# Spatial bias moved from a TensorE matmul to a GpSimd multiply and a VectorE add

**Profile.** One profiled execution on the slowest core, in us unless ns is written; L12 is line 12 of the kernel. 1 busy time (PEld: TensorE's weight loads), 2 busy tenths in 40 slices (PEclk: granted clock), 3 DMA queues, 4 the chain that ended last, 5 costly groups with the idle time before them and its releaser, 6 DMA issues.

```text
span 3260.5 us, 50561 instructions; the slowest of 8 cores (3250.2 to 3260.5 us)
## 1 busy us (share of the span) xinstructions
PE 3083.2 (95%) x16384; PEld 1489.9 (46%) x16384; DVE 1810.7 (56%) x3654; ACT 1015.7 (31%) x1584; POOL 577.3 (18%) x868
## 2 busy tenths in 40 slices
PE   3888999999999999999999999999999999999997
PEld 1343444444444444444444444444444444444453
DVE  3155465564647546465564646556475464646645
ACT  1222333323333332332323323332333323323331
POOL 1012022130201202012130211303012130211302
PEclk9989999999999999999999999999999999999999
DMA  7998444544435444444544445444354544445433
GB/s 178 213 226 224 169 149 155 188 170 157 163 141 188 174 166 161 154 165 155 188 168 148 171 142 189 169 156 175 139 180 155 176 168 160 156 152 184 166 117 120
DMA packets 98752, 544.46 MB, mean 167 GB/s; under 512 B 11074, under 2 KB 19266, under 8 KB 46148
## 3 DMA queue, kind: packets, MB, share of 16 engines
q1 hardware_dynamic: 76324, 477.74, 41.2%
q0 software_dynamic: 22176, 63.48, 9.0%
HBM read 512.37 MB, written 58.72 MB: 175 GB/s over the span
## 4 chain that ended last, share of the span: by engine, by line
PE 75%; DVE 9%; issue 6%; DMA 6%; POOL 3%; ACT 1%; DVEq 0%; SPq 0%; POOLq 0%; ACTq 0%
PE bank L343 39%; PE bank L335 15%; PE bank L414 6%; PE bank L437 5%; PE bank L349 3%; DMA ring<-wall 2%; DVE Hp L677 2%; DMA Xr<-x 2%; POOL Xr L934 1%; DVE Fp L673 1%; PE bank L479 1%; PE bank L477 1%; DVE F L824 1%; DVE Fp L674 1%; DMA Fp<-x 1%
## 5 line engine op out<-in xcount | busy, mean ns | idle before, releaser
L335 PE MATMUL bank<-ring,hT 128*128 128x512 bf16 x4096 | 929.0, 388 | 31.5 <-DVE Fp L674 23.7
L343 PE MATMUL bank<-hT,ring 128*128 128x512 bf16 x4096 | 899.8, 380 | 7.8 <-DMA ring<-wall 7.8
L335 PEld LDWEIGHTS bank<-ring,hT 128*128 128x128 bf16 x4096 | 405.2, 100 | 546.2 <-issue 99.2
L343 PEld LDWEIGHTS bank<-hT,ring 128*128 128x128 bf16 x4096 | 398.6, 98 | 479.7 <-issue 12.7
L542 ACT ACTIVATE junk<-Xr 128x1024 bf16<-128x1024 f32 x128 | 134.9, 1054 | 581.7 <-DVE Xr L804 499.3
L973 POOL TENSOR_TENSOR st_rs<-st_rs,mh 128x4 f32<-128x4 f32 x64 | 64.8, 1012 | 1267.9 <-DVE st_rs L747 1267.9
L717 DVE TENSOR_TENSOR Bp<-bank,cpk 128x512 bf16<-128x512 f32 x64 | 42.4, 683 | 432.4 <-PE bank L359 432.4
L343 PE MATMUL bank<-retT,ring 128*128 128x512 bf16 x1024 | 237.5, 380 | 21.9 <-ACT retT L579 21.9
L414 PE MATMUL bank<-ring,mergedT 128*128 128x512 bf16 x1024 | 231.8, 382 | 22.2 <-DVE mergedT L796 16.2
L437 PE MATMUL bank<-ring,h1T 128*128 128x512 bf16 x1024 | 243.3, 381 | 0.0
L343 PE MATMUL bank<-gu,ring 128*128 128x512 bf16 x1024 | 238.4, 381 | 2.4 <-DMA ring<-wall 2.4
(11 more groups left out here) (85 smaller groups left out, 3403.2 us busy)
## 6 DMA issues: line engine op xcount, KB each, us to landing
ring<-wsc SPq DMA_DIRECT2D x360, 1024.0 KB, 6.3
Fp<-x SPq DMA_DIRECT2D x64, 512.0 KB, 11.9
Xr<-x SPq DMA_DIRECT2D x64, 512.0 KB, 9.2
out<-Xr POOLq DMA_DIRECT2D x64, 512.0 KB, 5.0
ring<-wall POOLq DMA_DIRECT2D x24, 1024.0 KB, 19.5
wsc<-ring SPq DMA_DIRECT2D x24, 1024.0 KB, 17.8
cs<-cstab SPq DMA_DIRECT2D x16, 384.0 KB, 9.2
pb<-p POOLq DMA_DIRECT2D x64, 64.0 KB, 3.8
```

What stands on the lines that cost most here:

```text
L335: ins = h.matmul(o, lhsT=hv[:, kt, chunk(c)], rhs=w[:, kt, :], start=(kt == 0), stop=(kt == 7))
L343: ins = h.matmul(o, lhsT=w[:, kt, chunk(m)], rhs=src[:, kt, :], start=(kt == 0), stop=(kt == 7))
```

**Old kernel.**

| | us |
|---|---|
| median of 3 runs | 3263.02 |
| lowest, highest | 3262.51, 3594.55 |
| the profiled execution, its own time | 3262.07 |
| its span, slowest core (core 1) | 3260.5 |
| spans of the 8 cores | 3250.2 to 3260.5 |
| PE busy | 3083.2 (95%), 16384 matmuls |
| DVE busy | 1810.7 (56%) |
| ACT busy | 1015.7 (31%) |
| POOL busy | 577.3 (18%) |
| granted TensorE clock, mean | 0.98 |

**Reference program.**

```python
D_MODEL, CHUNK, SGU_GROUPS, SGU_GROUP_DIM = 1024, 128, 4, 256
proj = einsum('bsd,de->bse', rms_norm(x, g_mixer), w_in)      # 8192 columns, split in 9
q, k, v, ret_gate, su, sv, sgu_gate, merge_ret, merge_sgu = split(proj)
...
u = gelu(su); v = unit_norm(gelu(sv))                          # (B, S, 1024)
# within chunks of 128 positions, per group of 256 channels, ws causal:
mixed = einsum('gij,bnjgd->bnigd', ws_causal, v) + bs.T[None, None, :, :, None]
sgu = u * mixed * silu(sgu_gate)
```

**Patch.** The bias matmul goes. GpSimd multiplies the gated u tile by the bias row, broadcast over the partitions and the four chunks, into one of four f32 slots (F2), which the merge and the embedding gate use later in the supertile. VectorE evacuates a mixed tile in two operations: mixed times u, written back to PSUM, then plus GpSimd's product, into gu. The second waits for the first and for GpSimd. GpSimd's eight multiplies stand in its program between the loads of the weight blocks 9 and 10 of the first supertile; the last four wait for the evacuation that frees their F2 slot. The bias comes as 128 equal rows from the host.

```diff
# TensorE
-                h.wait_ge(const_pool, 2)
-                h.wait_ge(const_dve, 6)
+                h.wait_ge(const_dve, 1)
 ...
                 for dt in range(8):
                     o = claim("mix", s, dt)
-                    h.matmul(o, lhsT=ones2[0:2, :], rhs=browr[0:2, g, :], start=True, stop=False)
                     for c in range(NCH):
-                        ins = h.matmul(o[:, chunk(c)], lhsT=vbuf[:, c, chunk(dt)], rhs=wsT[:, chunk(g)], start=False,
-                                       stop=(c == NCH - 1))
+                        ins = h.matmul(o[:, chunk(c)], lhsT=vbuf[:, c, chunk(dt)], rhs=wsT[:, chunk(dt // 2)], start=True,
+                                       stop=True)
                     done(ins, "mix", s, dt)
# VectorE, mix(s, dt)
                 h.wait_ge(gated, 8 * s + dt + 1)
                 h.wait_ge(*full("mix", s, dt))
-                h.tensor_tensor(out=gu[:, dt, :], in0=bank[k][:], in1=gu[:, dt, :], op=ALU.mult).then_inc(bank_evac[k], 1)
+                h.tensor_tensor(out=bank[k][:], in0=bank[k][:], in1=gu[:, dt, :], op=ALU.mult).then_inc(mixed, 1)
+                h.wait_ge(mixed, 8 * s + dt + 1)
+                h.wait_ge(biased, 8 * s + dt + 1)
+                h.tensor_tensor(out=gu[:, dt, :], in0=bank[k][:], in1=F2[:, dt % 4], op=ALU.add).then_inc(bank_evac[k], 1)
# VectorE, f2_slot
-                elif s > 0:
-                    h.wait_ge(xadd_done, 8 * s)
+                else:
+                    h.wait_ge(*evac("mix", s, 4 + i))
# GpSimd, after the rstd of sv
-                release(s, 10)
+                release(s, 4)
+                if s == 0:
+                    h.wait_ge(bs_in, 16)
+                for dt in range(8):
+                    h.wait_ge(gated, 8 * s + dt + 1)
+                    if dt >= 4:
+                        h.wait_ge(*evac("mix", s, dt - 4))
+                    h.tensor_tensor(out=v3(F2[:, dt % 4], NCH, 128), in0=v3(gu[:, dt, :], NCH, 128),
+                                    in1=browb[:, dt // 2].unsqueeze(1).to_broadcast([128, NCH, 128]), op=ALU.mult).then_inc(biased, 1)
+                release(s, 6)
```

More of the change, by code:

```diff
@@ L162, in build_program @@
     ident_d = nc.dram_tensor("ident", [128, 128], F32, kind="ExternalInput").ap()
-    bs2_d = nc.dram_tensor("bs2", [2, 512], F32, kind="ExternalInput").ap()
+    bsb_d = nc.dram_tensor("bsb", [128, 512], F32, kind="ExternalInput").ap()
     out_d = nc.dram_tensor("out", [TOK, D], F32, kind="ExternalOutput").ap()
@@ L181, in build_program @@
         wsT = sb("wsT", [128, 512], BF16)
-        ones2 = sb("ones2", [2, 128], BF16)
-        browr = sb("browr", [2, 4, 512], BF16)
+        browb = sb("browb", [128, 4, 128], F32)
         mh = sb("mh", [128, 8], F32)
@@ L234, in build_program @@
         const_dve = sem("const_dve")
+        biased, mixed = sem("biased"), sem("mixed")
         a_h, sq_done = sem("a_h"), sem("sq_done")
@@ L292, in build_program @@
         GPLE = cpk[:, C_GPLE:C_END]
-        bs2, hi2f, lo2f, hi2 = F2[0:2, 0, :], F2[0:2, 1, :], F2[0:2, 2, :], Bp[0:2, 0, :]
         wsp = Fp[:, 0, :]
@@ L470, in _ @@
                 if s == 0:
-                    h.wait_ge(const_pool, 2)
-                    h.wait_ge(const_dve, 6)
+                    h.wait_ge(const_dve, 1)
                 h.wait_ge(svn_done, 4 * s + 4)
                 for dt in range(8):
-                    g = dt // 2
                     o = claim("mix", s, dt)
-                    h.matmul(o, lhsT=ones2[0:2, :], rhs=browr[0:2, g, :], start=True, stop=False)
                     for c in range(NCH):
-                        ins = h.matmul(o[:, chunk(c)], lhsT=vbuf[:, c, chunk(dt)], rhs=wsT[:, chunk(g)], start=False,
-                                       stop=(c == NCH - 1))
+                        ins = h.matmul(o[:, chunk(c)], lhsT=vbuf[:, c, chunk(dt)], rhs=wsT[:, chunk(dt // 2)], start=True,
+                                       stop=True)
                     done(ins, "mix", s, dt)
@@ L833, in _ @@
                             in1=wsp[:, W_MASK:W_WST].unsqueeze(1).to_broadcast([128, 4, 128]), op=ALU.mult).then_inc(const_dve, 1)
[L834 to L844, removed]
             h.wait_ge(cpk_in, 16)
@@ L942, in _ @@
             h.dma_start(out=ident[:], in_=ident_d[:, :]).then_inc(id_in, 16)
-            h.memset(ones2[:], 1.0).then_inc(const_pool, 1)
             h.memset(mh[:], -0.5).then_inc(const_pool, 1)
@@ L946, in _ @@
             h.dma_start(out=wpp[:], in_=wpp_d[:, :, :]).then_inc(wpp_in, 16)
-            h.wait_ge(const_pool, 2)
+            h.wait_ge(const_pool, 1)
             for c in range(NCH):
@@ L1036, in release @@
                         h.dma_start(out=v3(ring[:, k], 8, 512), in_=wsc_d[b, :, :, :]).then_inc(ring_in[k], 16)
-            h.dma_start(out=bs2, in_=bs2_d[:, :]).then_inc(bs_in, 16)
+            h.dma_start(out=browb[:].rearrange("p g i -> p (g i)"), in_=bsb_d[:, :]).then_inc(bs_in, 16)
             h.dma_start(out=wsp[:, 0:W_END], in_=wspack_d[:, :]).then_inc(ws_in, 16)
@@ L1124 @@
     cpack[:, C_GPLE:C_END] = gp.reshape(8, 128).T
-    bs2 = np.ascontiguousarray(np.broadcast_to(bs.reshape(1, 512), (2, 512))).astype(f32)
+    bsb = np.ascontiguousarray(np.broadcast_to(bs.reshape(1, 512), (128, 512))).astype(f32)
     ident = np.eye(128, dtype=f32)
@@ L1137 @@
         in_maps.append({"x": xs[i], "p": ps[i], "wall": wall, "wpp": wpp, "cpack": cpack, "wspack": wspack, "cstab": cstab,
-                        "ident": ident, "bs2": bs2})
+                        "ident": ident, "bsb": bsb})
     res = run_bass_kernel_spmd(nc, in_maps, core_ids=list(range(N_CORES)))
```

**Forecast.** The prediction took TensorE (95% busy) to bound the kernel, though in the mix stage it runs hardly ahead of VectorE. It summed 3263.0 + 11.5 (later v starts) + 3.5 (block 10's load) = 3278 us, between 3264 and 3290.

**After the run.** Change in run time: +0.4%.

The changed kernel takes 3276.87 us (median of 6 runs, 3274.29 to 3279.65), the kernel before 3263.74 us in the same comparison (median of 5, 3262.51 to 3265.05). The ratio is 1.004, with a 95% interval of 1.0026 to 1.0054: slower by 0.4%, clear of noise. Some executions of every kernel fall into a slower state of the chip; all times and ratios in this document from here on are of the others alone. The table reads the two traces; its stretches are means over the 8 cores and the 15 supertiles after the first, worked out from the starts of the matmuls.

A forecast was written before the change was run, and what follows sets the result against it.

The forecast's parts named there:

- The first v tile starts later, +0.72 us in each supertile: Start of the v stage: mixed tile 0's bank is free only after two dependent operations; +11.5 us over 16 supertiles.
- That this delay is all it costs: The v stage: beyond the 0.72 us later start in each supertile, the forecast counted no further cost there.
- The saved TensorE time becomes waiting and is worth nothing: Mix stage: the at most 41 us of TensorE time removed with the bias matmul becomes waiting.
- The later pairs cost nothing: Mixed tiles after the first: pairs of operations come every 1.41 us, ahead of v tiles taking 1.74, and cost nothing.
- GpSimd keeps up, and its contention with VectorE is not what counts: GpSimd's multiplies, about 1.2 us each, keep up; rival: SBUF contention makes pairs 2.2 us, 3331 us; over 2% slower: 0.04.
- The load of block 10 is issued later, +3.5 us once: First supertile: the load's issue moves from 116.28 to about 128.4, behind GpSimd's multiplies; +3.5 us, between 0 and 8.

**Why the total was right and two of its terms were not.**

The kernel became 0.4% slower (3276.87 us, against 3263.74) because each supertile's first v tile takes the PSUM bank of the first mixed tile, and that bank is now free only after two dependent VectorE operations. With that one tile evacuated in one operation, and all else of the change in place, the kernel took 3253.61 us, a ratio of 0.9973 to the kernel before. The forecast was 3278 us, slightly slower. The path it named is the right one. But the two terms for what the delay costs in a supertile were off by 0.5 and 0.7 us in opposite directions, both for the same reason: the clock of TensorE at times falls to half (1.2 GHz in place of 2.4), which the forecast left out. That the sum came so near is in part luck.

A below is the stretch from the last sg matmul to the first v matmul, B that of the v and retention gate matmuls, both as means.

- **The first v tile starts later, +0.72 us in each supertile.** The mechanism is right and is the main cause. In the last supertile, at full clock, the first v matmul starts 1.70 us after VectorE turns to the mixed tiles, against 0.88 before, where TensorE was just finishing the mix: +0.82. But this was read from a supertile at full clock, where A was 7.18 us. In most supertiles part of the mix ran at 1.2 GHz, TensorE and not VectorE set A, and A was 7.91 on average. So A grew only to 8.11: +0.20, not +0.72. The granted clock of the mix stage in each supertile would have shown it.
- **That this delay is all it costs.** This term was put at nothing without a reason, and it failed: B grew by 0.74 us. TensorE ran 77.4 us a core of it at the half clock, 52.4 before. At half speed 25.0 us of low clock cost 12.5 us, 0.78 per supertile. With tile 0 in one operation it was 46.6 us, and B was shorter by 0.98. The Trainium skill, "TensorE: Matmul & The Clock Gate", section "What's actually happening", says that the gate follows how busy the array has been recently. The traces agree in kind: with a wait of about 1.1 us before v it was 77.4 us, and 74.1 without GpSimd's multiplies; with about 0.2 us it was 46.6, and 54.1 without any second operation. The wait alone does not fix it: with the bias matmul kept and the two operations added it was 67.2 us after a wait of 0.29.
- **The saved TensorE time becomes waiting and is worth nothing.** Right for the changed kernel: with the two operations in place the period of a supertile is 197.11 us with the bias matmul and 197.14 without. It would be wrong for the matmul by itself: removed alone, it gave 3251.73 us, a ratio of 0.996, 0.74 us per supertile, since A then fell from 7.91 to VectorE's pace of 7.21. So the change gives away a gain of 0.74 us beside the 0.91 it loses: against the kernel with only the matmul removed its evacuation costs 1.65 us per supertile, and against the kernel with tile 0 in one operation 1.81.
- **The later pairs cost nothing.** Right: they come 1.47 us apart (3121.43, 3122.90; 1.41 was forecast), ahead of v tiles at 1.73. TensorE waited once in each supertile for a mixed tile's second operation, and with tiles 1 to 7 still in pairs the kernel has lost nothing (period 195.33 against 195.49 without any pair).
- **GpSimd keeps up, and its contention with VectorE is not what counts.** Right. Its multiply takes 1184 ns. It stretches VectorE's gate multiply from 425 to 654 ns, but without the multiplies the kernel took 3271.83 us, still 1.0022 times the kernel before, and its period was only 0.11 us shorter than the changed kernel's.
- **The load of block 10 is issued later, +3.5 us once.** The issue moved to 128.44 us, as forecast, but the wait that was read as its price is another block's. The stage that resumed at 147.64 us waited for block 11, whose issue moved only from 126.21 to 129.03. For block 10 no core waited before, and after the change three of eight did, 0.9 to 1.7 us. All waits for loads in B of the first supertile come to 6.30 us before and 6.99 after, means of 8 cores; without GpSimd's multiplies, where the loads are issued early again, to 5.23. So the later issue costs about 1.8 us once. That is an estimate from the last two, single executions of the two kernels, with cores up to 5 us apart in when they resume, and it lies within the forecast's 0 to 8. In the total it can't be seen: 13.1 us in the medians, of which the 15 periods explain 13.7.

The sum by what was measured, per supertile: +0.20 in A, +0.74 in B, nothing elsewhere, +0.91 in the period (which has one supertile fewer in its mean). The forecast had +0.72, 0 and 0. Over 16 supertiles its first term was too large by 8 us and its second too small by 12.

Timelines of the first supertile for the last point: the issue of block 11's load before (L913), then after (L901) the issues of blocks 10 and 11, and the stage that waits for block 11:

```profile
126.21 0.53 POOL L913 DMA_DIRECT2D ring<-wall  x1 [9.39 <-DMA wsc<-ring]
...
128.44 1.13 POOL L901 DMA_DIRECT2D ring<-wall  x2
...
147.93 13.93 PE L334 MATMUL bank<-ring,hT 128*128 128x512 bf16 x56 [4.30 <-DMA ring<-wall]
```

**What to carry to other kernels.**

When the engine that evacuates sets a bank's release, count the operations between its turning to the tile and the release: here a second dependent one was paid at once by the tile that claimed the bank next, although the evacuating engine was only 56% busy. Here only the first tile of the burst mattered. Look for such a tile, give it the short path, and let the others be slow. Before reading a stage's pace from one repetition, look at the granted clock of that stage in all of them: a stage in balance at full clock (7.18 us here) was TensorE-bound at the half clock (up to 8.25). And before calling removed work worthless, ask what it would be worth without the rest of the change.

**What the runs showed of the hardware.**

- The half clock came in a stage of transposes and short matmuls, and in the dense matmuls behind it, in 14 or 15 of the 16 supertiles on every core before, though TensorE was busy through the stage and waited only 0.05 us on average before v. After the change it came in all 16. Lengthening the wait at the end of the stage from 0.21 to 1.09 us (tile 0 in one operation or two) cost about as much again in the matmuls behind it: 0.90 us in A and 0.98 in B.
- The time of a stretch of dense matmuls follows the half clock: B was 27.3 us plus 0.50 times its time at the half clock, by a line through 120 stretches, in the kernel before as in the changed one.
- VectorE's multiply of two SBUF operands takes 654 ns on average beside GpSimd's multiply that reads SBUF, 425 without it. "SBUF — State Buffer" of the Trainium skill, section "Who interferes with whom", says that these two contend; the trace agrees.
- VectorE writing its product back to PSUM in f32 costs no more than writing bf16 to SBUF: 0.69 us against 0.68. A second operation that waits for the first starts 0.87 us after it (3121.43, 3122.30), where independent ones are 0.60 to 0.61 apart; with the result handed on through SBUF, in the branch merge of the kernel before, this was 0.80 (3188.42, 3189.22).
